# The causal mask of the sliding-window scores: added by VectorE instead of by TensorE in tiles 2 to 6

## The diff under test

In tiles 2 to 6, the two mask products of a sliding-window unit are left out, and the score products start their banks anew. VectorE adds the mask to both score banks in place, in one instruction of 1024 elements on each of 128 partitions, and waits for it before it takes the maxima. Tiles 0, 1 and 7 and the memory units are as they were.

```diff
+    def masked_later(ti, u):
+
+        return 1 < ti < NTILES - 1 and unit(u)[0] == "swa"
+
...
                 m0 = 128 if first_block(ti, u) else 0
-                for kv in range(2):
+                for kv in range(0 if masked_later(ti, u) else 2):
                     pe.matmul(ps[:, sb_ + kv, 0:512 - m0], lhsT=ident[:], rhs=mask[:].rearrange("p a b c -> p (a b c)")[:, m0:512], start=True, stop=False)
                 for cl in range(2):
                     for kv in range(2):
                         pr = slice(kv * 64, (kv + 1) * 64)
                         m = pe.matmul(ps[:, sb_ + kv, cl * 256:cl * 256 + s * 128 + 256 - k0], lhsT=mixT[pr, 2 * j + cl, tc], rhs=kT[pr, k0:s * 128 + 256],
-                                      start=False, stop=cl == 1)
+                                      start=masked_later(ti, u), stop=cl == 1 or masked_later(ti, u))
...
             sc = ps[:, sb_:sb_ + 2, :].rearrange("p a (b w) -> p a b w", b=2)[:, :, :, 0:w]
+            if masked_later(ti, u):
+                whole = ps[:, sb_:sb_ + 2, :]
+                i = dve.tensor_tensor(out=whole, in0=whole, in1=bass.AP(mask, 0, [[512, 128], [0, 2], [1, 512]]), op=ALU.add)
+                max_done.then_inc(i, (ti, u, "mask"))
+                max_done.wait_ge(dve, (ti, u, "mask"))
             i = dve.tensor_reduce(out=halves(soft[:, k, 0, :]), in_=sc, axis=AX.X, op=ALU.max, negate=True)
```

## The program it belongs to

```python
def decoder_layer(x, ...):
    x = x + 0.5 * rms_norm(swiglu(rms_norm(x, ln1), w1_in, w1_out), post1)
    xn = rms_norm(x, ln_mix)
    q_swa, k_swa, v_swa, q_mem, x_rnn, g_rnn = split(xn @ w_in)
    o = concat([swa(q_swa, k_swa, v_swa), mem_attend(q_mem), rg_lru(x_rnn, g_rnn)]) @ w_out
    x = x + rms_norm(o, post_mix)
    return x + 0.5 * rms_norm(swiglu(rms_norm(x, ln2), w2_in, w2_out), post2)

def swa_prompt(q, k, v, sinks):          # blocks of 128 queries, 256 keys each
    s = einsum('bnqkgd,bnskd->bnkgqs', qb, kk) * HEAD_DIM ** -0.5
    rel = (arange(128)[:, None] + 128) - arange(256)[None, :]
    mask = (rel >= 0) & (rel <= 128)
    p = sink_softmax(where(mask, s, -1e30), sinks)
    return einsum('bnkgqs,bnskd->bnqkgd', p, vv)
```

## The kernel as it stood

| | |
|---|---|
| time, median of 3 runs (lowest, highest) | 2654.91 us (2613.4, 2883.97) |
| the profiled execution's own time | 2622.36 us |
| its span, slowest core (all cores) | 2620.3 us (2600.7 to 2620.3) |
| TensorE busy | 2431.6 us (93%) |
| VectorE busy | 1181.7 us (45%) |
| ScalarE busy | 997.1 us (38%) |
| chain that ended last | TensorE 86%, ScalarE 5%, issue 3%, VectorE 3% |
| 950 to 2080 us: TensorE, VectorE busy | 1105.39, 579.91 of 1130 us |
| 950 to 2080 us: granted clock of TensorE | 1.00 |

### Profiler output for the unedited kernel

The page is one execution under the profiler, slowest core; times in us unless marked ns, Lnnn a source line. Parts: engine busy times, 40 slices in busy tenths (PEclk is TensorE's granted clock), DMA queues, the critical chain, the costliest instruction groups (busy, mean ns, idle before and its releaser), DMA issues.

```text
span 2620.3 us, 40341 instructions; the slowest of 8 cores (2600.7 to 2620.3 us)
## 1 busy us (share of the span) xinstructions
PE 2431.6 (93%) x13725; PEld 1142.1 (44%) x13725; DVE 1181.7 (45%) x2017; ACT 997.1 (38%) x2041; POOL 217.7 (8%) x535
## 2 busy tenths in 40 slices
PE   4999875799999999999999999999999999999898
PEld 2444332454444444444444444444444444444343
DVE  1112246222654645445544645445554645457422
ACT  3112255321454524344334524344434524355311
POOL 2001112010001000100001000100001000100100
PEclk9999876899999999999999999999999999999999
DMA  9959886675725537354737537354735537343551
GB/s 222 215 84 144 145 183 110 160 146 177 225 75 177 162 122 215 118 163 137 222 100 208 156 123 220 115 167 137 218 105 173 157 110 236 100 150 117 139 147 59
DMA packets 109703, 402.37 MB, mean 154 GB/s; under 512 B 14080, under 2 KB 15008, under 8 KB 109120
## 3 DMA queue, kind: packets, MB, share of 16 engines
q1 hardware_dynamic: 98576, 351.78, 43.5%
q0 software_dynamic: 10208, 46.14, 12.5%
q10 hardware_dynamic: 720, 1.87, 0.3%
HBM read 399.92 MB, written 59.51 MB: 175 GB/s over the span
## 4 chain that ended last, share of the span: by engine, by line
PE 86%; ACT 5%; issue 3%; DVE 3%; DMA 2%; POOL 1%; SPq 0%; ACTq 0%; DVEq 0%; POOLq 0%
PE ps L788 45%; PE ps L823 23%; PE ps L896 5%; PE ps L867 4%; PE psb L571 2%; PE psb L612 2%; PE ps L591 1%; ACT xn L996 1%; DMA x_s<-x_sample 1%; PE ps L595 1%; PE ps L627 1%; ACT junk L983 1%; DMA xs<-mem_prompt 1%; PE ps L841 1%; ACT P L1020 1%
## 5 line engine op out<-in xcount | busy, mean ns | idle before, releaser
L788 PE MATMUL ps<-xnT,ring 128*128 128x512 bf16 x5632 | 1262.5, 382 | 3.3 <-DVE xnT L1284 1.8
L788 PEld LDWEIGHTS ps<-xnT,ring 128*128 128x128 bf16 x5632 | 541.1, 98 | 647.7 <-issue 36.3
L823 PE MATMUL ps<-ring,gT 128*128 128x512 bf16 x2640 | 583.7, 380 | 0.0
L823 PEld LDWEIGHTS ps<-ring,gT 128*128 128x128 bf16 x2640 | 255.6, 98 | 302.3 <-issue 5.8
L1179 ACT ACTIVATE th<-ps 128x512 f32<-128x512 f32 x264 | 158.1, 599 | 454.1 <-PE ps L788 439.2
L1498 DVE SCALAR_TENSOR_TENSOR th<-th,ps 128x512 f32<-128x512 f32 x264 | 181.4, 687 | 285.2 <-ACT th L1179 284.2
L1299 DVE TENSOR_TENSOR tmp<-ps,gpost 128x1024 f32<-128x1024 f32 (+1 forms) x99 | 121.0, 1223 | 356.5 <-ACT junk L1006 353.1
L1006 ACT ACTIVATE junk<-ps 128x1024 bf16<-128x1024 f32 (+1 forms) x99 | 101.3, 1023 | 460.7 <-PE ps L823 366.8
L1608 POOL TENSOR_TENSOR small<-small,cols 128x1 f32<-128x1 f32 (+1 forms) x200 | 40.4, 202 | 2123.4 <-ACT junk L1006 1459.2
L1502 DVE SCALAR_TENSOR_TENSOR gT<-th,ps 128x512 bf16<-128x512 f32 x264 | 181.7, 688 | 67.6 <-PE ps L788 52.9
L1020 ACT ACTIVATE P<-ps,soft 128x256 bf16<-128x256 f32 (+1 forms) x360 | 165.2, 474 | 93.3 <-DVE soft L1321 39.7
(11 more groups left out here) (221 smaller groups left out, 1611.5 us busy)
## 6 DMA issues: line engine op xcount, KB each, us to landing
ring<-scr_i SPq DMA_DIRECT2D x308, 512.0 KB, 7.6
ring<-scr_o SPq DMA_DIRECT2D x143, 512.0 KB, 5.5
ring<-scr_m SPq DMA_DIRECT2D x42, 512.0 KB, 7.4
x_res<-x_prompt SPq DMA_DIRECT2D x32, 512.0 KB, 15.6
y_prompt<-x_res SPq DMA_DIRECT2D x32, 512.0 KB, 2.7
ring<-scr_z SPq DMA_DIRECT2D x28, 512.0 KB, 5.6
xs<-x_prompt SPq DMA_DIRECT2D x24, 512.0 KB, 7.1
ring<-w_ffn_in POOLq DMA_DIRECT2D x22, 512.0 KB, 23.1
```

Source lines behind the costliest of these rows:

```text
L788: m = pe.matmul(ps[:, b, :], lhsT=slab(use(fi, ti), p)[:, kc % 4, k:k + 128], rhs=buf[:, kc, :], start=kc == 0, stop=kc == 7)
L823: m = pe.matmul(ps[:, b, :], lhsT=g_at(fi, ti, fc)[:, s * 128:(s + 1) * 128], rhs=slab(use(fi, ti), p)[:, fc % 2, half * 512:(half + 1) * ...
```

## Expected

TensorE was taken as the bound, busy 1105 of 1130 us; 21.6 us of products saved less 5.5 us of waits gave -16 us, laid on about 2619 us: 2603 us, range 2588 to 2640.

## Timing with the edit

Change in run time: -0.29%.

| | before | with the change |
|---|---|---|
| time, median (lowest) | 2615.65 us (2613.4) | 2607.98 us (2603.9) |
| ratio, 95% interval | | 0.9971, 0.9960 to 0.9982 |
| span of the profiled execution, slowest core | 2620.3 us | 2603.0 us |
| TensorE, VectorE busy | 2431.6, 1181.7 us | 2403.6, 1224.9 us |

The kernel is 7.7 us faster (2615.65 - 2607.98): inside the range, the right way, and half of the 16 us that were forecast. On the chip that ran four of the experiments (the mask left out, the addition alone, the post-norm first, the kernel before once more) cores 0 to 3 ran at a lower granted clock in most executions, in the traces with stretches at 0.81, so those are read on cores 4 to 7; what names no core is core 5, as ahead of the prediction.

What follows compares the result with a forecast made beforehand.

Steps and rivals of the forecast that it cites:

- TensorE bounds the place, so its work counts in full: Tiles 2 to 6: TensorE gets back 0.54 us in each of 40 units, 21.6 us in all.
- The addition costs 1.22 us on VectorE and mostly hides: 40 additions, about 1.3 us each with the semaphore, 52 us on an engine 51% busy, mostly hidden in feed-forward slots.
- The place between the feed-forwards gives back 1.1 us, five times: One unit per tile delays the post-norm product freeing banks 2 and 3; TensorE stands about 1.1 us, 5.5 us in all.
- Sum: -21.6 + 5.5 = -16 us: Whole change: mask products saved on TensorE less its new waits between the feed-forwards, a net gain of 16 us.
- new waits that pull it down: Slower case: waits lower this stretch's granted clock from 1.00 to about 0.98, adding some 23 us, near 2626 us.
- laid on about 2619 us: Base time for the forecast, set from the profiled execution's 2622.4 us and the lowest run's 2613.4 us.

Runs made afterwards that it cites:

- the mask left out: Tiles 2 to 6 with neither the mask products nor the addition, so their scores are unmasked; ratio to the kernel before 0.990 (0.9857 to 0.9942).
- the addition alone: VectorE's addition made while the mask products also stay, so the mask is added twice in tiles 2 to 6; ratio to the kernel before 1.0053.
- the post-norm first: Changed kernel, but between the two feed-forwards VectorE does the post-norm ahead of the addition and the maxima; ratio to the kernel before 0.997.

## Review

### Why the prediction was right in kind, with a gain twice too large

**The main cause.** The change takes 21.6 us of mask products off TensorE in tiles 2 to 6 and gives 5.9 us back in five new waits. About 5 us more are lost because TensorE's granted clock falls to half six times in these tiles, where it fell three times before. On one core that leaves 10.7 us between the output projections of tile 1 and of tile 7 (1660.2 to 1649.5 us). The time, which is that of the slowest of eight cores, fell by 7.7 us, 2615.65 to 2607.98.

**TensorE bounds the place, so its work counts in full: right.** With the mask left out entirely, a tile took 290.3 us on core 4, against 294.5 us for one of before without a fall: 4.2 us, and eight times 0.54 is 4.3.

**The addition costs 1.22 us on VectorE and mostly hides: right.** It took 1224 ns, and of its 40 places only the five at the change of feed-forward made TensorE wait. With those five units left to TensorE, no such wait remained, and the kernel took 0.9942 (0.9923 to 0.9961) of the time before, against 0.997 (0.9953 to 0.9987) for the whole change on the same chip: fewer units moved, more gained. Waits and products explain 3.2 us of that step (5.9 of waits less 5 x 0.54 of products); that the rest lies in the falls of the clock, of which the cores of that run had two to seven, is likely and not shown.

**The place between the feed-forwards gives back 1.1 us, five times: right.** The trace shows 1.11 us at one of them, 5.9 us in all: the addition and the maxima stand ahead of the post-norm product that frees two banks. Putting that product first did not help. The wait moved to the bank that the first gate product frees, since the exponentials stand ahead of it on ScalarE, and became 13.8 us.

**"Sum: -21.6 + 5.5 = -16 us": both terms were right, a third was missing, the clock.** The prediction took the granted clock as 1.00 throughout, which was a mean over 1130 us that hides three falls, and named new waits that pull it down only as the way to a slower kernel, at 23 us. In size it was about 5 us: a fall costs some 1.7 us, three before against six after. Nor did a fall follow one of the new waits: on core 5 the clock stays up after the new wait at 1258 us, and falls at 1402 us behind a wait for ScalarE that was there before. The falls also explain most of what the addition cost when it was made on top of the mask products: 16.7 us between the same two points, of which 5.8 are waits and six further falls 10.2.

**What was luck.** The forecast of 2603 us came within 5 us of 2607.98 partly because it was laid on about 2619 us, where the kernel before measured 2615.65: the gain was 8.3 us too large, the base 3.4 too high.

**Why 7.7 us and not 10.7.** When both kernels ran once more on one chip, 11 executions of the kernel before and 7 of the changed one, the median of all cores' times went from 2610.6 to 2599.4 us, 11.2 less, and the median of the slowest core's from 2615.1 to 2607.4, 7.7 less. So a typical core gained what the trace of one core shows, and the cores of the changed kernel lie farther apart. What sets them apart is open; in the trace taken there one core had a seventh fall and took 3.2 us longer than the others between the two output projections.

**What stays open** is what decides whether the clock falls. In the first traces of both kernels, on all eight cores, every fall in these tiles begins within 1.6 us of the end of a wait of TensorE for ScalarE of 2.1 to 2.5 us. But of twelve such waits on core 4 before, three were followed by a fall, and of thirteen with the change, six. Twelve of the thirteen are not new; the other one, in tile 7, grew from 1.74 to 2.09 us, and on six of the eight cores a fall follows it. On core 5, tile 3, TensorE runs through the same products and the same waits for ScalarE's norm, before and after. Before, with the granted clock behind it (the 4 us from 1415 us):

```profile
1393.06 0.61 PE L571 MATMUL psb<-ident,xn 128*128 128x128 bf16 x8 [2.45 <-ACT xn L996]
...
1414.37 0.61 PE L571 MATMUL psb<-ident,xn 128*128 128x128 bf16 x8 [2.28 <-ACT xn L996]
```

```profile
1415.00:1419.00 4.00, 4.00 (x30) 2.12 (x28) 1.42 (x2) 2.93 (x6) 0.93 (x3) 1.00 1.45 244
```

and with the change (the 4 us from 1402 us):

```profile
1380.13 0.61 PE L575 MATMUL psb<-ident,xn 128*128 128x128 bf16 x8 [2.45 <-ACT xn L1000]
...
1401.44 0.61 PE L575 MATMUL psb<-ident,xn 128*128 128x128 bf16 x8 [2.28 <-ACT xn L1000]
```

```profile
1402.00:1406.00 4.00, 4.00 (x19) 1.68 (x17) 1.42 (x2) 3.00 (x6) 0.90 (x3) 0.57 0.95 262
```

The clock is 1.00 after the wait of 2.28 us in one kernel and 0.57 after the same wait in the other. Both kernels repeat their count of falls in a second execution (three and six on most cores, one or two more on single ones), so the count goes with the kernel; but with the one unit of a tile left on TensorE, cores of one execution had from two to seven, with the same 25.0 us of waits for the norm on two that are furthest apart. What decides that was not tried.

### What to carry to other kernels

Work that is moved from a full engine to a half-empty one gains its full price wherever the full engine does not come to wait for the receiving one. So look for the few places where the receiving engine must release a buffer soon, and leave the work there as it was: with 35 of 40 units moved the ratio was 0.9942, with all 40 it was 0.9971. When TensorE bounds the time and has gaps that cannot be avoided, count the falls of its clock behind such gaps in both traces before the account is closed. Reordering two jobs in one queue can move the wait, as it did here, to whatever stands behind the later job on the next engine.

### What was not expected of the hardware

The clock fell to half behind waits of 2.1 to 2.5 us in stretches whose mean reads 0.99 or 1.00, so a mean over a tile hides the falls: three cost about 5 us in all. The Trainium skill, "TensorE: Matmul & The Clock Gate", section "Part 1: The HAM clock gate (the "warmup" mystery)", says that activity is what releases the clock and that the gate gives either half or all of it. The traces of the kernel before and of the changed kernel agree in that every fall in these stages goes to 0.50 and comes at or behind a wait of TensorE; the 0.81 that is named with the result is a third share, which that sentence does not cover. That the same waits bring a fall in one kernel and none in another is shown here with 0.57 against 1.00.
